# Token rows stored once, overflow rows picked earlier, and down weights requested ahead of the next group's gate and up weights

### Which function is being tuned?

```python
top_v, top_i = lax.top_k(in_grp, E_TOP_K)              # 2 of 32 experts for each token
gates = jnp.sum(jax.nn.one_hot(expert_id, N_EXPERTS, dtype=jnp.float32) * top_w[..., None], axis=1)
hid = jax.nn.silu(jnp.einsum('td,edf->tef', t, w_gate)) * jnp.einsum('td,edf->tef', t, w_up)
out = jnp.einsum('tef,efd->td', hid * gates[..., None].astype(hid.dtype), w_down)
```

### Which lines change?

The token copy in HBM holds each token once instead of twice, and the gather reads token numbers (0 to 383) from a second column of the slot table, while the scatter of results keeps the numbers 0 to 767 of the first. In SyncE's loop the down weights of group n are requested before the gate and up weights of group n + 1 instead of after them. At the end of the groups, TensorE picks the overflow rows and transposes the hidden rows of group 14 before the gate and up product of group 15 instead of after it.

```diff
-        h2_dram = nc.dram_tensor("token_rows", [2 * T, D], F32).ap()
+        h2_dram = nc.dram_tensor("token_rows", [T, D], F32).ap()
...
-                                    in_offset=bass.IndirectOffsetOnAxis(ap=tab_u[:, 16 * n:16 * n + 1], axis=0),
-                                    bounds_check=2 * T - 1, oob_is_err=False).then_inc(xg_in[b], 16)
+                                    in_offset=bass.IndirectOffsetOnAxis(ap=tab_u[:, 16 * n + 8:16 * n + 9], axis=0),
+                                    bounds_check=T - 1, oob_is_err=False).then_inc(xg_in[b], 16)
...
             for n in range(2, NG):
+                expert_down(sp, n, n % 2, (2 * n, 2 * n + 1))
                 if n < NG - 1:
                     expert_gate_up(sp, n + 1, 1 - n % 2, (2 * n + 2, 2 * n + 3))
-                expert_down(sp, n, n % 2, (2 * n, 2 * n + 1))
...
-            chain.do(pool.iota(codes[:, :, :, :], pattern=[[T, 2], [P, NTILE], [0, 16]], base=0, channel_multiplier=1))
+            pool.iota(codes[:, :, :, 0:8], pattern=[[T, 2], [P, NTILE], [0, 8]], base=0, channel_multiplier=1)
+            chain.do(pool.iota(codes[:, :, :, 8:16], pattern=[[0, 2], [P, NTILE], [0, 8]], base=0, channel_multiplier=1))
...
-            pool.wait_ge(h2_out, 32 + 32)
+            pool.wait_ge(h2_out, 32 + 16)
...
             n = NG - 1
+            rows_T(pe, NG, 3)
+            hidden_T(pe, n - 1, 0)
             pe.wait_ge(gu_in[1], NG // 2 * 16 * GU_LOADS[1])
             gate_up(pe, n, 1)
-            hidden_T(pe, n - 1, 0)
-            rows_T(pe, NG, 3)
...
-            for k in range(2):
-                act.dma_start(h2_dram[T * k:T * k + T, :].rearrange("(j p) c -> p j c", p=P), h2).then_inc(h2_out, 16)
+            act.dma_start(h2_dram.rearrange("(j p) c -> p j c", p=P), h2).then_inc(h2_out, 16)
```

### Where does the old version spend its time?

How to read it: one execution, slowest core, us unless ns; L and a number is a source line. 1 busy time by engine, 2 the same in 40 slices (tenths; PEclk the granted TensorE clock), 3 DMA queues, 4 the chain that set the end, 5 groups by cost and what they waited for, 6 DMA issues and landing times.

```text
span 1134.2 us, 32888 instructions
## 1 busy us (share of the span) xinstructions
PE 1028.8 (91%) x14684; PEld 618.1 (54%) x14684; DVE 579.9 (51%) x1257; ACT 341.7 (30%) x798; POOL 165.5 (15%) x218
## 2 busy tenths in 40 slices
PE   5999999999998999999999999979988987787895
PEld 4555447666655676675757666654773332232243
DVE  2354015778775657566766656624572322322336
ACT  4222112544442445453545444322420000000002
POOL 7000000221030203030321303000021211111000
PEclk9999999999998989989999898989998988888999
DMA  9955558653201202111021200134499999999963
GB/s 348 355 191 195 203 185 249 190 161 117 75 1 37 78 29 68 44 44 60 29 78 30 65 32 22 32 114 118 197 411 401 403 414 412 412 409 408 376 265 149
DMA packets 88670, 210.06 MB, mean 185 GB/s; under 512 B 15927, under 2 KB 27746, under 8 KB 83927
## 3 DMA queue, kind: packets, MB, share of 16 engines
q1 hardware_dynamic: 78788, 190.08, 45.4%
q10 hardware_dynamic: 5187, 12.70, 3.4%
q0 software_dynamic: 4560, 5.26, 1.3%
HBM read 200.62 MB, written 18.06 MB: 193 GB/s over the span
## 4 chain that ended last, share of the span: by engine, by line
PE 75%; DMA 11%; DVE 5%; issue 4%; SPq 3%; ACT 1%; POOL 0%; ACTq 0%; POOLq 0%; DVEq 0%; PEldq 0%
PE ps L1709 17%; DMA misc<-in_moe_w_up 9%; PE ps L1265 6%; PE ps L568 6%; PE ps L632 6%; PE ps L1782 4%; SPq L1228 3%; PE ps L1962 3%; PE ps L550 2%; PE ps L1668 2%; PE ps L1863 2%; PE ps L482 2%; PE ps L600 1%; PE ps L1285 1%; PE ps L708 1%
## 5 line engine op out<-in xcount | busy, mean ns | idle before, releaser
L1709 PE MATMUL ps<-hT,ring_a 128*128 128x384 f32 x624 | 209.3, 489 | 2.8 <-DVE hT L2407 1.8
L1709 PEld LDWEIGHTS ps<-hT,ring_a 128*128 128x128 f32 x624 | 115.9, 190 | 82.4 <-issue 7.2
L1265 PE MATMUL ps<-misc,um_a 128*64 128x512 f32 x128 | 70.0, 709 | 32.8 <-DMA misc<-in_moe_w_up 31.4
L1324 ACT ACTIVATE um_a<-ps 128x256 f32<-128x256 f32 x17 | 6.5, 384 | 270.5 <-PE ps L1265 270.5
L568 PEld LDWEIGHTS ps<-ring_a 32*32 32x32 f32 x6144 | 62.5, 106 | 38.8 <-issue 25.5
L2499 DVE SCALAR_TENSOR_TENSOR um_a<-ps,mum,um_a 128x252 f32<-128x252 f32 (+1 forms) x162 | 57.2, 409 | 50.1 <-ACT um_a L2169 49.1
L1318 DVE COPY um_a<-ps 128x256 f32<-128x256 f32 x17 | 7.2, 423 | 145.3 <-PE ps L1274 145.3
L568 PE MATMUL ps<-ring_a 32*32 32x32 f32 x6144 | 71.0, 195 | 8.9 <-issue 7.5
L1265 PE MATMUL ps<-ring_a,um_a 128*64 128x512 f32 x288 | 63.7, 594 | 9.1 <-DMA ring_a<-in_moe_w_up 7.6
L632 PE MATMUL ps<-ring_a,mixm 128*128 128x512 f32 x96 | 55.0, 655 | 0.0
L1265 PEld LDWEIGHTS ps<-misc,um_a 128*64 128x64 f32 x128 | 20.1, 163 | 61.6 <-issue 56.7
(11 more groups left out here) (468 smaller groups left out, 2004.2 us busy)
## 6 DMA issues: line engine op xcount, KB each, us to landing
ring_a<-in_w_ada SPq DMA_DIRECT2D x9, 2048.0 KB, 11.0
ring_a<-in_w_in SPq DMA_DIRECT2D x9, 2048.0 KB, 8.4
ring_a<-in_moe_w_gate SPq DMA_DIRECT2D x18, 1024.0 KB, 13.5
ring_a<-in_moe_w_up SPq DMA_DIRECT2D x18, 1024.0 KB, 16.1
ring_a<-in_moe_w_down SPq DMA_DIRECT2D x18, 1024.0 KB, 16.3
ring_a<-in_w_out SPq DMA_DIRECT2D x59, 256.0 KB, 2.6
misc<-in_moe_w_gate SPq DMA_DIRECT2D x16, 512.0 KB, 10.5
misc<-in_moe_w_up SPq DMA_DIRECT2D x16, 512.0 KB, 15.0
```

Of the source, the lines that this page charges most:

```text
L1265: mm = pe.matmul(ps[h, 2 + b, :], xgT[:, b, k, h], gate_up_tile(b, x, k), start=(k == 0), stop=(k == KT - 1), tile_position=(0, CH * x), s ...
L1709: mm = pe.matmul(ps[:, t % 4 if isinstance(t, int) else t, 0:T], slot(n)[:, k, P * c:P * c + P], hT[:, k, :], start=(k == 0), stop=(k == K ...
```

### How long did it take before?

| | |
|---|---|
| time, median of 3 runs (lowest to highest) | 1133.83 us (1132.35 to 1134.39) |
| the profiled execution: its own time | 1136.05 us |
| the profiled execution: its span | 1134.2 us |
| TensorE busy, share of the span | 91% |
| VectorE / ScalarE / GpSimd busy | 51% / 30% / 15% |
| moved by DMA | 210.06 MB, mean 185 GB/s |
| DMA rate in the 40 us windows from 840 to 1040 us | 405 to 412 GB/s |

### What did the forecast say?

The prediction took the kernel to be bound by a full DMA stream of about 410 GB/s from the first expert weights on. Terms: -3.8 + 8 + 5.1 - 6 = +3.3 us, perhaps 1 us returned; forecast 1136.0 us, range 1128.0 to 1146.0.

### Did it help?

The kernel now needs 1.1% more time.

The changed kernel took 1145.45 us (median of 5 runs, 1143.3 to 1154.14) against 1133.83 us before. The ratio is 1.0107, with an interval of 1.0080 to 1.0134: about 12 us slower.

The account below looks back on a forecast made before the run.

Parts of the forecast that it names:

- The idle stretch at the start: Near 857 to 865 us, group 3's gate and up request waits behind group 2's down weights: about 8 us of idle DMA.
- One more pair of down weights ahead of each gate and up load: After the idle stretch, 2.1 MB of down weights stand ahead of each gate and up load, the last too: 5.1 us lost.
- early pick: At the end, 5.5 us of picking overflow rows move into TensorE's wait for the last weights: 6 us gained with shared wait.
- The copy that is no longer stored: One copy of the token rows, 1.57 MB, leaves the DMA stream at 409 GB/s: 3.8 us gained.
- Warmer TensorE: Over the groups, a warmer TensorE in the evener rhythm may return 1 us.

### Why was the prediction right in direction and too small?

**What made the kernel slower.** The request order did, by about 13 us: with SyncE's order alone put back the changed kernel took 1135.4 us, ratio to the kernel before 0.9990 (0.9964 to 1.0015), against 1.0107 with it. SyncE issues in order and waits before a request until the buffer is free. A down buffer comes free only at the end of a down product, which TensorE does after the gate and up product, the transposes and the gathered rows. Gate and up requests whose buffer is already free now stand behind it: 5.9 us after the product's end in one group, where the kernel before asked 0.1 us after it. The queue then runs empty: the DMA share fell to 0.45 and 0.27 in single windows, and the rate from 410 to 367 GB/s over the expert stream. When ScalarE's queue took the down requests at the same early moment, 10 of the 13 us were gone (ratio 1.0015, 0.9985 to 1.0045).

**Direction and time.** Forecast was slower, 1136.0 us with a range of 1128 to 1146; measured 1145.45 us, 0.55 us below the range's upper end. The change cost 12 us, not 2 to 3. Slower had a chance of 0.48, so the direction was favoured and no more. That the time still fell into the range is partly luck: one gain of the sum did not come, and its largest loss came from later groups in which the forecast took the stream to be full.

**The idle stretch at the start, forecast as 8 us: right in mechanism, too large.** It came where it was expected, between the end of group 2's load and the end of group 0's down product, and the gather landed 3.2 us sooner (4.88 instead of 8.12 us), where some 4 us were forecast. With the down weights asked for first for group 2 alone the kernel took 1138.95 us, by the ratios (1.0026 against 0.9990) 4.1 us more than with the order fully put back; the two intervals overlap, so this size is rough.

**One more pair of down weights ahead of each gate and up load, forecast as 5.1 us once: the wrong mechanism.** The step took the stream to stay full after the first gap, so that only the place of the bytes mattered. It did not stay full: about 9 us were lost again in later groups (1.0107 against 1.0026), and this is net of what the early pick gave back there, as said below. The check that was missing is how long the queue lasts until the next request goes out. When a gate and up load has landed, at most one group of requests stands behind it, 6.3 MB, which is 6.3 MB / 410 GB/s = 15.3 us. The next request now waits for a gate and up product of 9.4 to 10 us (groups 5, 7, 9, 11 and 13), the transposes and a down product of 3.65 us: 14.8 us from the start of group 7's product to the next request (959.64 to 974.47 us). Even the upper bound leaves next to nothing, and the trace shows that less was left: part of those bytes had moved by the time the load landed (959.40 us), the stream stayed full for 11 us more (4.6 MB at 416 GB/s) and then ran at a share of 0.24 for the 4 us until the request.

**The copy that is no longer stored, forecast as -3.8 us: not gained.** Stored once alone the kernel took 1134.5 us, ratio 0.9994 (0.9977 to 1.0011). The step valued bytes at the full rate because the engines were full at that moment. The 1.57 MB were gone, but between 848 and 880 us the stream also moved 1.05 MB less than before (327 and 415 GB/s in the two halves instead of 420 and 388), since the next request waits for TensorE, not for the stream. By group 15, 1.1 us of the 3.8 were left, too little to be seen in the time.

**The early pick, forecast as -6 us: gained in the changed kernel, but not once the order is right.** With the order put back TensorE did save the time in front of the overflow group, and then waited 4.64 us for that group's weights. With half of that last load left out the kernel with the early pick fell by 5.1 us (ratio 0.9945 instead of 0.9990), and with the late pick by 1.8 us, to a ratio of 0.9978 whose interval (0.9949 to 1.0007) still holds no change at all. So with the load out of the way the early pick was 3.7 us ahead of the late one (0.9945 against 0.9978, intervals that overlap a little). In the changed kernel itself the overflow product started without such a wait. Group 15's product in the chain that ended last, before and then after:

```profile
1074.50 8.78 PE ps L1265 x32
```

```profile
1084.90 15.12 DMA misc<-in_moe_w_up
1100.07 7.09 PE ps L1265 x32
```

From there to the end took 1152.3 - 1100.07 = 52.2 us instead of 1134.2 - 1074.50 = 59.7 us. Of these 7.5 us, 5.5 are the pick, which now lies in the wait for group 15's weights, and 1.7 the product itself (7.09 instead of 8.78 us). That wait had grown by the request order, so the parts do not add up one by one; no run has the new order without the early pick.

**Warmer TensorE, forecast as up to -1 us: not seen.** The mean granted clock was 0.86 from 900 to 1080 us against 0.90 from 900 to 1070 us before, and TensorE waited 53.8 instead of 31.4 us for the odd groups' weights.

What stays open: whether the 2.8 us that remained with the down requests on ScalarE's queue are a cost of their bytes going first or chance. The intervals overlap, but that kernel's trace still has dips in the stream (a share of 0.72 from 960 to 970 us), which speaks for a cost.

### What carries over to other kernels?

Order the requests of an in-order queue by the time at which their buffers come free, not by the time at which the data are wanted; or give requests that wait for a late event a queue of their own. Here the first was worth 13 us and the second 10. Before reordering, compare what is still in the queue (bytes over rate) with the time until the next request can go out: here at most 15.3 us, and in the trace 11 us, stood against 15 us, and the stream ran dry. Bytes taken from a full stream, or time taken from an engine, are worth their price only if the next request, or the next load, can move forward with them: the stored copy's 3.8 us came to nothing that the time shows, and so did the early pick's 6 us with the order put back.

### What did the runs show that was not expected?

The first gather of 128 rows took 4.88 us in the chain of the changed kernel, where the queue ran dry, and 8.12 us before, behind a full stream. The single copy of the rows is a rival for this, but the later gathers speak against it. In the changed kernel those into `early` are issued in the dips, those into `states` are not (issues from 900 to 1060 us, with the median us to landing at the end):

```profile
states<-token_rows,tab POOLq DMA_INDIRECT x5, 7.5
early<-token_rows,tab POOLq DMA_INDIRECT x4, 4.2
```

With the request order put back, so with the single copy and a full stream, both are slow:

```profile
states<-token_rows,tab POOLq DMA_INDIRECT x5, 7.7
early<-token_rows,tab POOLq DMA_INDIRECT x4, 7.1
```

A gate and up product took 8.8 us in the kernel before when TensorE had waited 5.40 us for its weights (group 9, at 976.48 us), and 7.09 us when it had waited 2.09 us (group 10, at 992.18 us). The granted clock was 1.00 from 965 to 970 us, with TensorE busy throughout, and 0.51, its lower level of 1.2 GHz, from 975 to 980 us, after 5 us in which TensorE was busy for 1.09 us.

The same kernel before had medians of 1133.83, 1136.27 and 1138.23 us in the three comparisons, so differences between runs of different comparisons are read from the ratios, not from the times.
